# The gMLP front of a two-layer trunk: the v bias moves from VectorE adds into the matmul, and loads and products are reordered

**Trace summary.** The page is one execution under the profiler, slowest core; times in us unless marked ns, Lnnn a source line. Parts: engine busy times, 40 slices in busy tenths (PEclk is TensorE's granted clock), DMA queues, the critical chain, the costliest instruction groups (busy, mean ns, idle before and its releaser), DMA issues.

```text
span 893.3 us, 7888 instructions; the slowest of 8 cores (868.4 to 893.3 us)
## 1 busy us (share of the span) xinstructions
PE 629.2 (70%) x2714; PEld 284.9 (32%) x2714; DVE 505.2 (57%) x1120; ACT 219.7 (25%) x446; POOL 408.9 (46%) x430
## 2 busy tenths in 40 slices
PE   6889899957687776867676666768983556455565
PEld 2447775542242322424232222224540002001001
DVE  4589998476447373563827456342544736437443
ACT  4367845120212111120201212012321201202101
POOL 1111910056456555464565555542017555555651
PEclk9999999977898999999999999899896558555557
DMA  8999978999999999999999999998959999999995
GB/s 237 323 334 333 332 269 271 277 266 314 318 322 321 325 320 325 308 315 326 321 326 314 323 319 320 323 319 256 341 175 301 333 310 319 294 314 315 324 326 184
DMA packets 62079, 272.32 MB, mean 305 GB/s; under 512 B 7172, under 2 KB 7428, under 8 KB 57688
## 3 DMA queue, kind: packets, MB, share of 16 engines
q0 software_dynamic: 55856, 202.99, 70.7%
q1 hardware_dynamic: 6184, 68.83, 24.2%
HBM read 271.27 MB, written 0.26 MB: 304 GB/s over the span
## 4 chain that ended last, share of the span: by engine, by line
DMA 56%; PE 19%; DVE 15%; issue 4%; POOL 4%; ACT 1%; SPq 0%; POOLq 0%; DVEq 0%; ACTq 0%
DMA arena<-in_v_table,arena 37%; DMA arena<-in_u_table,arena 14%; PE acc L1135 7%; DMA raw<-in_stream 6%; DVE wsp L602 4%; PE acc L1026 4%; POOL arena L369 2%; DVE arena L813 2%; POOL arena L377 1%; PE bank L1080 1%; PE bank L1224 1%; PE bank L1156 1%; PE bank L996 1%; DVE junk L779 1%; DVE junk L782 1%
## 5 line engine op out<-in xcount | busy, mean ns | idle before, releaser
L1135 PE MATMUL acc<-arena 128*128 128x512 f32 (+1 forms) x768 | 384.4, 770 | 228.1 <-DMA arena<-in_v_table,arena 205.5
L813 DVE SCALAR_TENSOR_TENSOR arena<-arena,mid 128x1024 f32<-128x1024 f32 x192 | 231.0, 1219 | 237.5 <-DMA arena<-in_u_table,arena 237.5
L377 POOL DMA_INDIRECT arena<-in_v_table,arena x192 | 181.4, 945 | 205.6 <-PE acc L1135 178.9
L1135 PEld LDWEIGHTS acc<-arena 128*128 128x128 f32 (+1 forms) x768 | 116.6, 201 | 489.1 <-issue 412.3
L369 POOL DMA_INDIRECT arena<-in_u_table,arena x192 | 182.1, 948 | 179.6 <-DVE arena L784 115.6
L530 ACT ACTIVATE arena<-arena 128x4 f32<-128x4 f32 x48 | 9.9, 206 | 408.8 <-DVE arena L813 408.8
L602 DVE TENSOR_TENSOR wsp<-raw,wsp 128x2048 bf16<-128x2048 f32 x36 | 86.0, 2419 | 21.4 <-ACT wsp L413 21.4
L413 ACT CAST wsp<-raw 128x2048 bf16<-128x2048 f32 x36 | 66.7, 1897 | 50.1 <-DMA raw<-in_stream 36.8
L971 PE MATMUL mid<-wsp,arena 128*128 128x512 bf16 x144 | 39.0, 433 | 8.0 <-ACT wsp L413 5.2
L540 ACT ACTIVATE arena<-ident,arena 128x128 f32<-128x128 f32 x128 | 40.8, 389 | 7.9 <-DVE arena L823 7.9
L823 DVE SCALAR_TENSOR_TENSOR arena<-arena,routing 128x4 f32<-128x4 f32 x48 | 10.7, 224 | 54.1 <-ACT arena L530 54.1
(11 more groups left out here) (216 smaller groups left out, 506.9 us busy)
## 6 DMA issues: line engine op xcount, KB each, us to landing
raw<-in_stream SPq DMA_DIRECT2D x25, 2048.0 KB, 17.9
wsp<-in_stream SPq DMA_DIRECT2D x4, 2048.0 KB, 16.2
arena<-in_u_table,arena POOLq DMA_INDIRECT x192, 17.1
arena<-in_v_table,arena POOLq DMA_INDIRECT x192, 16.5
raw<-in_stream SPq DMA_DIRECT2D x2, 1024.0 KB, 10.8
wsp<-in_stream SPq DMA_DIRECT2D x2, 1024.0 KB, 10.3
arena<-in_v_bias SPq DMA_DIRECT2D x1, 1280.0 KB, 24.2
xres<-in_x_main SPq DMA_DIRECT2D x1, 512.0 KB, 4.5
```

Of the source, the lines that this page charges most:

```text
L377: pool.indirect_dma_start(v_rows[g % V_RING], None, v_tables[layer], bass.IndirectOffsetOnAxis(ap=expert[:, r, k:k + 1], axis=0)) \
L813: nc.vector.scalar_tensor_tensor(u_rows[g % U_RING], u_rows[g % U_RING], 1.0, mid[:, :], ALU.mult, ALU.mult, accum_out=dots[:, r, k:k + 1] ...
L1135: mm = nc.tensor.matmul(dst, weights, v_rows[g % V_RING][:, 512 * half:512 * half + 512], start=g == 0, stop=g == last)
```

**Timings so far.**

- time, median of 3 runs: 884.78 us (884.74 to 891.67)
- span of the profiled execution, slowest core: 893.3 us (cores 868.4 to 893.3)
- busy share PE, DVE, ACT, POOL: 70%, 57%, 25%, 46%
- HBM read: 271.27 MB, 304 GB/s over the span
- chain that ended last: DMA 56%, PE 19%, DVE 15%
- first v product; last gMLP product done: 14.6 us; 171.6 us
- chunk 5 in its raw buffer: 59.8 us
- chain of waits in the front: transfers to 59.8 us, VectorE to 111.8 us (one v chunk's bias adds 0.69 + 0.43 + 0.43 us), then TensorE to 171.6 us

**Computes.**

```python
def chunk_gmlp(h, w_in, b_in, ln_g, ln_b, w_s, b_s, w_out, b_out):
    z = jax.nn.gelu(h @ w_in + b_in)                  # h: (1, 512, 1024), w_in: (1024, 6144)
    u, v = z[..., :GMLP_HALF], z[..., GMLP_HALF:]     # 3072 each
    v = layernorm(v, ln_g, ln_b)
    v = v.reshape(B, S // 128, 128, 8, 384)
    w = w_s * mask[None]                              # chunk-causal, 128 x 128 in each of 8 groups
    v = jnp.einsum('gij,bnjgc->bnigc', w, v) + b_s.T[None, None, :, :, None]
    y = u * v.reshape(B, S, GMLP_HALF)
    return y @ w_out + b_out

# layer 0: x += chunk_gmlp(rmsnorm(x)); x += peer_layer(rmsnorm(x))
# layer 1: x += window_sink_attention(rmsnorm(x)); x += peer_layer(rmsnorm(x))
# peer_layer: 8 heads pick 16 of 16384 experts for each token, whose rows are gathered from two tables
```

**Patch.**

- The v bias is loaded as three rows of float32 by GpSimd's queue. GpSimd splits them into three bf16 rows, each the rest that the rows above it leave, in pieces of 512, 512 and 2048 columns.
- After a v chunk's products, a matmul with three rows of ones adds the three bias rows into the bank; two more do so for the 64 positions before. VectorE's adds and the broadcast load (two transfers) are gone, and Gelu reads PSUM.
- Chunk 0 is loaded and cast in four quarters, with x_prev loaded behind the second.
- GpSimd's loads of the mixing matrices, keys and a row wait for chunk 5, not chunk 2. The spread of b_s and the row sums' products go behind v chunk 0 and u chunk 0; GpSimd's two passes for mix_add go group by group.
- In `mix` the main products of two tiles are issued, then the two products of 64 rows, one on each half of the rows.

```diff
-            sp.dma_start(xe, x_prev).then_inc(sem("xe_loaded"), 16)
-            sp.dma_start(spread_row[:, :], b_s).then_inc(sem("bs_loaded"), 16)
             for c in range(NSPLIT):
                 if c >= RAW:
                     sp.wait_ge(lo_done, 2 * (c - RAW + 1))
                 if c == 0:
 
-                    sp.dma_start(raw[0][:, 0:CH // 2], stream[0, :, 0:CH // 2]).then_inc(sem("first_half_loaded"), 16)
-                    sp.dma_start(raw[0][:, CH // 2:CH], stream[0, :, CH // 2:CH]).then_inc(raw_loaded[0], 16)
+                    for q in range(QUARTERS):
+                        at = slice(CH // QUARTERS * q, CH // QUARTERS * (q + 1))
+                        loaded = sem(f"quarter_loaded{q}") if q < QUARTERS - 1 else raw_loaded[0]
+                        sp.dma_start(raw[0][:, at], stream[0, :, at]).then_inc(loaded, 16)
+                        if q == 1:
+                            sp.dma_start(xe, x_prev).then_inc(sem("xe_loaded"), 16)
                 else:
                     sp.dma_start(raw[c % RAW][:, :], stream[c]).then_inc(raw_loaded[c % RAW], 16)
-                if c < 2:
-
-                    at = slice(0, 512) if c == 0 else slice(512, HALF)
-                    sp.dma_start(vbias[:, at], v_bias[at].partition_broadcast(P)).then_inc(sem(f"vbias_loaded{c}"), 16)
+                if c == 1:
+                    sp.dma_start(spread_row[:, :], b_s).then_inc(sem("bs_loaded"), 16)
...
+            def bias_pieces():
...
+                pool.wait_ge(sem("vbias_loaded"), 16)
+                for n, at in enumerate((slice(0, 512), slice(512, 1024), slice(1024, HALF))):
+                    done = 7 * n
+                    for m in range(2):
+                        nc.gpsimd.tensor_copy(bias_part[:, at], bias_rest[:, at]).then_inc(sem("bias_split"), 1)
+                        pool.wait_ge(sem("bias_split"), done + 3 * m + 1)
+                        nc.gpsimd.tensor_scalar(bias_part[:, at], bias_part[:, at], row_at[0:3, m:m + 1], None, ALU.mult) \
+                            .then_inc(sem("bias_split"), 1)
+                        pool.wait_ge(sem("bias_split"), done + 3 * m + 2)
+                        nc.gpsimd.tensor_tensor(bias_rest[:, at], bias_part[:, at], bias_rest[:, at], ALU.subtract) \
+                            .then_inc(sem("bias_split"), 1)
+                        pool.wait_ge(sem("bias_split"), done + 3 * m + 3)
+                    nc.gpsimd.tensor_copy(bias_rows[:, at], bias_rest[:, at]).then_inc(sem("bias_split"), 1)
+                pool.wait_ge(sem("bias_split"), 21)
...
+            pool.dma_start(bias_rest, v_bias.partition_broadcast(3)).then_inc(sem("vbias_loaded"), 16)
...
-            pool.wait_ge(raw_loaded[2], 16)
+            bias_pieces()
+            pool.wait_ge(raw_loaded[1], 32)
...
-                    if c < 2:
-                        dve.wait_ge(sem(f"vbias_loaded{c}"), 16)
-                    else:
-                        split_lo(c + 2)
-                    dve.wait_ge(sem("v_mm"), c + 1)
-                    nc.vector.tensor_tensor(vm[:, 512 * c:512 * c + 512], mids[c % 2], vbias[:, 512 * c:512 * c + 512],
-                                            ALU.add).then_inc(sem("v_biased"), 1)
-                    dve.wait_ge(split_used, c + 1)
-                    for z in range(2):
-                        at = slice(OWN * z, OWN * z + OWN)
-                        nc.vector.tensor_tensor(ve[at, c, :], pb[4 + c % 2][at, 0:256],
-                                                vbias[at, 512 * c + 256 * z:512 * c + 256 * z + 256],
-                                                ALU.add).then_inc(sem("v_biased"), 1)
-                    if c < 2:
-                        split_lo(c + 2)
+                    split_lo(c + 2)
                     if c:
                         v_stats(c - 1)
...
                 if c >= 2:
-                    pe.wait_ge(sem("v_biased"), 3 * (c - 1))
+                    pe.wait_ge(sem("v_gelu"), 2 * (c - 1))
...
+                if c < 3:
+                    pe.wait_ge(sem("ones_bf_ready"), 1)
+                    pe.wait_ge(sem("bias_split"), 7 * (c + 1))
+                mm = nc.tensor.matmul(bank, ones_bf[0:3, :], bias_rows[:, 512 * c:512 * c + 512], start=False, stop=True)
                 mm.then_inc(sem("v_mm"), 1)
...
+                for z in range(2):
+                    at = 512 * c + 256 * z
+                    mm = nc.tensor.matmul(bank_e[OWN * z:OWN * z + OWN, 0:256], ones_bf[0:3, 0:OWN], bias_rows[:, at:at + 256],
+                                          start=False, stop=True)
                 mm.then_inc(split_used, 1)
...
-                for f in range(4):
-                    ft, z = 4 * c + f, f // 2
-                    g = ft // FT_GROUP
-                    rows_ = slice(OWN * z, OWN * z + OWN)
-                    nc.tensor.matmul(mix_bank(c, f), vm[:, P * ft:P * ft + P], wm[:, g, :], start=True, stop=False)
-                    mm = nc.tensor.matmul(mix_bank(c, f), ve[rows_, c, P * (f % 2):P * (f % 2) + P], wp[rows_, g, :],
-                                          start=False, stop=True)
+                for pair in ((0, 2), (1, 3)):
+                    for f in pair:
+                        ft = 4 * c + f
+                        nc.tensor.matmul(mix_bank(c, f), vm[:, P * ft:P * ft + P], wm[:, ft // FT_GROUP, :],
+                                         start=True, stop=False)
+                    for f in pair:
+                        g, z = (4 * c + f) // FT_GROUP, f // 2
+                        rows_ = slice(OWN * z, OWN * z + OWN)
+                        mm = nc.tensor.matmul(mix_bank(c, f), ve[rows_, c, P * (f % 2):P * (f % 2) + P], wp[rows_, g, :],
+                                              start=False, stop=True)
                 mm.then_inc(sem("mix_mm"), 1)
```

More of the change, by code:

```diff
@@ L41 @@
 NSPLIT = NV + NU + NOUT
-ROWSUM_AFTER = 4
+QUARTERS = 4
 D_Q0, D_KV, D_Q, D_WO, D_Q1 = 0, 4, 5, 7, 9
@@ L86, in build @@
         ones = sb("ones", [P, P])
+        ones_bf = sb("ones_bf", [P, P], BF16)
+        row_at = sb("row_at", [P, 2])
         iota16 = sb("iota16", [P, TOPK])
@@ L116, in build @@
         u_T = a.take(HALF).rearrange("p (f t) -> p f t", f=FT)
-        vbias = a.take(HALF)
-        mix_add = vbias.rearrange("p (f t) -> p f t", f=FT)
+        mix_add_flat = a.take(HALF)
+        mix_add = mix_add_flat.rearrange("p (f t) -> p f t", f=FT)
         wm = a.take(1024).rearrange("p (g i) -> p g i", g=GROUPS)
@@ L124, in build @@
         heT = [a.take(256, BF16).rearrange("p (k t) -> p k t", k=KT) for _ in range(2)]
+        y_at = a.at
         yf = [a.take(512) for _ in range(2)]
@@ L133, in build @@
         heTf = vm[:, D:D + 512].rearrange("p (k t) -> p k t", k=KT)
+        bias_rest = mix_add_flat[0:3, :]
+        bias_part = vm[0:3, HALF // 2:HALF].bitcast(BF16)
+        bias_rows = arena[0:3, y_at:y_at + HALF // 2].bitcast(BF16)
         a = Area()
@@ L226, in parts, with hi_seen @@
             return [w[:, 0:CH // 2].bitcast(BF16), w[:, CH // 2:CH].bitcast(BF16)]
+        def hi_seen(c, h):
+            return 2 * (h + 1) if c == 0 else QUARTERS + 2 * (c - 1) + h + 1
         def mix_bank(c, f):
@@ L304, in _ @@
         def _(pool):
+            def bias_pieces():
+                nc.gpsimd.memset(ones_bf[:, :], 1.0).then_inc(sem("ones_bf_ready"), 1)
+                nc.gpsimd.memset(row_at[:, :], 1.0).then_inc(sem("row_at"), 1)
+                for n in range(2):
+                    pool.wait_ge(sem("row_at"), n + 1)
+                    nc.gpsimd.affine_select(out=row_at[:, n:n + 1], in_=row_at[:, n:n + 1], pattern=[[0, 1]],
+                                            compare_op=ALU.is_ge, fill=0.0, base=-1 - n,
+                                            channel_multiplier=1).then_inc(sem("row_at"), 1)
+                pool.wait_ge(sem("row_at"), 3)
+                pool.wait_ge(sem("vbias_loaded"), 16)
[12 more added lines that the diff above has]
+                pool.wait_ge(sem("bias_split"), 21)
             pool.dma_start(cols[:, :], columns).then_inc(sem("cols_loaded"), 16)
+            pool.dma_start(bias_rest, v_bias.partition_broadcast(3)).then_inc(sem("vbias_loaded"), 16)
             nc.gpsimd.memset(ident[:, :], 0.0).then_inc(sem("pool_chain"), 1)
@@ L334, in _ @@
             pool.wait_ge(sem("bs_ready"), 2)
-            pool.wait_ge(sem("v_biased"), 3 * NV)
             sums = [rowsum[:, g, :].unsqueeze(1).broadcast_to([P, FT_GROUP, P]) for g in range(GROUPS)]
@@ L340, in _ @@
                 nc.gpsimd.tensor_tensor(mix_add[:, ft, :], sums[g], gain, ALU.mult).then_inc(sem("mix_add_scaled"), 1)
-            for g in range(GROUPS):
-                ft = slice(FT_GROUP * g, FT_GROUP * (g + 1))
                 pool.wait_ge(sem("mix_add_scaled"), g + 1)
@@ L407, in split_hi, with first_quarter @@
                 for h in halves:
-                    if c == 0 and h == 0:
-                        act.wait_ge(sem("first_half_loaded"), 16)
-                    else:
```

(66 more changed lines are left out.)

**Estimate beforehand.** The prediction took TensorE to bound the gMLP front, with the retrieval starting when it is done. Its terms, 6 + 3.5 + 1.5 - 2 = 9 us won, less half a microsecond, gave 876.3 us, range 869.5 to 884 us.

**Effect.** New time over old: 1.0208, so slower.

The changed kernel takes 906.52 us (median of 4 runs, 903.3 to 928.36), the kernel before 888.22 us beside it. The ratio is 1.0208, with a 95% interval from 1.0158 to 1.0258: about 18 us slower. The ratio leaves out slow runs such as that of 928.36 us, whose cores 4 to 7 showed a lower clock. The slowest core is core 5 in both profiled executions (893.3 us before, 902.0 us after), so the two traces are read on that core.

A forecast was written before the change was run, and what follows sets the result against it.

The forecast's parts named there:

- What bounds the kernel: In the gMLP front, TensorE all but sets the end, about 171 us, and the retrieval starts when it is done.
- The step that failed: On GpSimd, splitting the bias takes seven passes over 3072 elements, 30 us, in time for the third chunk at 40 us.
- its strongest rival: The bias split on GpSimd takes 63 us and stalls the kernel to about 905 us; chance of slower by over 1%: 0.11.
- The likely case: The bias split on GpSimd runs at the copy and subtract rates nearby, 2.34 us for 1024 elements, 30 us in all.
- The v stage: TensorE's waits for ScalarE's casts and VectorE's bias adds in the v products shrink, 6 us won.
- the 5 to 8 us forecast: Without the broadcast bias and with the mixing loads behind chunk 5, weight chunks 1 to 5 land 5 to 8 us earlier.
- Hardly earlier: TensorE's first products, at 14.6 us before, start hardly earlier, as x_prev lands behind two quarters.
- The bias products: Six added bias products on TensorE cost about 0.33 us each, 2 us in all.
- The u stage: VectorE loses three bias adds of 1.55 us, so TensorE's waits near 110 to 120 us go, 3.5 us won.
- The pairing: Mixing products of 64 rows overlap on different array halves, saving up to 12 times 0.21 us, counted as 1.5 us.
- the forecast's sum: Over the gMLP front, 6 + 3.5 + 1.5 - 2 = 9 us won, less half a microsecond for the unseen.

**Why the kernel was slower, and where the prediction failed.**

**The main cause.** GpSimd splits the v bias into three bf16 rows in 21 instructions, which took 58.7 us, from 12.1 to 70.7 us. TensorE needed the last piece at 49.3 us, stood for 21.5 us, and then ran at a reduced clock for 2.4 us more. With only that split replaced by a cast of one row to bf16, and all else of the change kept, the ratio went from 1.0208 to 0.9919. The whole gMLP ended 18.0 us later than before (189.6 against 171.6 us), and the timed median rose by the same amount (906.52 against 888.22 us).

**What bounds the kernel: held.** The forecast said that TensorE sets the end of the gMLP and that the retrieval follows one for one. It did, in both directions: 18 us later gave 2.1%, and with only the pairing of the mixing products added to the kernel before, the gMLP ended 7.0 us earlier (average of the eight cores; 8.3 us on core 5) and the time fell by 0.9%. The closest pair are two kernels run side by side, the change with one cast for the split and the change with x_prev loaded first: 24.8 us apart at the end of the gMLP on their slowest cores, 24.4 us apart in their spans.

**The step that failed: that the split would be ready for the third chunk at about 40 us.** The split was sized at 30 us, all seven passes over the 3072 columns at the rates of a copy and a subtraction, and took 58.7 us. Two things were wrong with that.

- The multiply by a value of each partition had no row of its own in the trace of before, and was counted like a copy, at 1 ns for each column, by this row of the kernel before:

```profile
59.83 1.03 POOL L328 COPY arena<-arena 64x1024 f32<-64x1024 f32 x1 [19.82 <-DMA arena<-in_mix_prev]
```

  It is the dearest pass: 1.57 us for 512 columns when VectorE is idle, against 0.60 us for a cast and 1.15 us for a subtraction. The last piece of 2048 columns has such rows too, in stretches in which VectorE was idle: 1.88 us for the cast, 4.07 us for the subtraction, and 5.43 us for the multiply, this one on core 0:

```profile
59.29 5.43 POOL L333 TENSOR_SCALAR arena<-arena,row_at 3x2048 bf16<-3x2048 bf16 x1
```

  Added up, as an estimate, the 21 instructions are 39 us of undisturbed work, 17 us of it in the multiplies, where the forecast had 6. With the 1.4 us between them the split would have ended at about 53 us, and TensorE, ready at 49.3 us, would still have waited 3 to 4 us.
- The other 18 us or so come with VectorE's work beside it. While VectorE split weights, the same multiply of 512 columns took 5.59 us. VectorE lost too. Its timeline in the changed kernel, beside the split and behind it:

```profile
50.20 9.13 DVE L647 TENSOR_TENSOR wsp<-raw,wsp 128x2048 bf16<-128x2048 f32 x2
...
87.34 4.49 DVE L647 TENSOR_TENSOR wsp<-raw,wsp 128x2048 bf16<-128x2048 f32 x2 [0.68 <-ACT wsp L446]
```

The same two subtractions took 9.13 us beside GpSimd's passes and 4.49 us alone, 2.25 us each. The times fit two engines that take turns: GpSimd's subtraction ended at 53.28 us, one subtraction of VectorE then takes until 55.5 us, GpSimd's cast (1.88 us alone) until 57.4 us, where 57.18 us was measured, and VectorE's second until 59.4 us, where 59.33 us was measured. In the same way each of the two multiplies of 2048 columns took 5.43, 7.35 or 9.47 us on every one of the eight cores (within 0.01 us), steps of about 2 us, near the length of one subtraction of VectorE. The Trainium skill's page "SBUF — State Buffer", section "Who interferes with whom", states that a VectorE instruction with two inputs in SBUF contends with a GpSimd instruction that reads SBUF, and that such contention is an exclusive lock in which the order of issue decides who blocks. By that rule, the trace agrees: the turns just worked out end within 0.3 us of the rows. No run kept the split and took VectorE's work away, so how the 21.5 us divide between the two is worked out from rows and not shown by a run.

The forecast had named this outcome as its strongest rival, with 63 us for the split and about 905 us for the kernel (58.7 and 906.5 us measured), and gave it too little weight, 0.11 for a slower kernel. That its 63 us came so near is partly luck: it priced the subtractions as the dear passes, at 5.2 ns for each column, and they took 2.0 to 4.3 ns, while the multiplies, at 2 ns in the rival, took 3.0 to 10.9 ns. The likely case took the rates of rows beside which VectorE did little, although the only dear GpSimd rows in its view, 1.98 us for 384 columns, were those that ran beside a busy VectorE.

**The v stage: 6 us forecast, 5.5 us measured on core 5, 1.3 us on the average of the cores.** With the bias split cut to one cast, the v chunks ended at 75.6 us on core 5; before they ended at 79.6 us with 1.8 us of row sums among them. That is 2.2 us sooner although 3.3 us of bias products had come in, so 5.5 us of idle time went. The eight cores together show less: the v chunks ended at 77.1 us on the average, against 76.8 us before, which with the same two terms makes 1.3 us. Core 5, from which the forecast was made, was the latest of the eight before. The chunks did come sooner, by more than the 5 to 8 us forecast: ScalarE's casts of chunks 2 to 4 started at 28.1, 35.2 and 42.2 us instead of 37.1, 44.2 and 52.1 us. But the first v product came at 17.6 us, not 14.6 us: x_prev, loaded behind two quarters, landed at 12.9 us, and ScalarE and VectorE take it in order ahead of the main rows' casts. "Hardly earlier" was in fact 3 us later, on core 5 and on the average (17.9 against 14.9 us). Moving x_prev back did not pay either (0.9947 with the cast, 1.0216 with the split), as the next wait, the Gelu queued behind a cast, took its place.

**The bias products: 2 us forecast, 3.3 us measured** (0.32 + 0.23 us between starts, six times). The forecast had left out the second figure, the products for the 64 positions before.

**The u stage: 3.5 us forecast, 4.7 us measured** on core 5 with the one cast (75.6 to 104.8 us with 1.8 us of row sums, against 79.6 to 111.8 us), 4.0 us on the average. Part of it was lost again: a wait of 2.0 us for VectorE that the kernel before had at its first mixing product (at 111.8 us) came back at the third mix, where TensorE needs a bank that VectorE must first read, and TensorE ran slow behind it:

```profile
116.41 0.49 PE L1036 MATMUL mid<-arena 128*128 128x128 f32 x2 [2.01 <-DVE arena L681]
...
119.06 3.77 PE L1051 MATMUL acc<-bias_row,ones 1*128 1x512 f32 x4
122.76 7.96 PE L1058 MATMUL acc<-wsp,arena 128*128 128x512 bf16 x24
```

These two groups took 1.98 and 5.35 us in the kernel before, 4.4 us less (granted clock 0.60 in 120 to 130 us); seven of the eight cores show it, with 3.7 to 4.6 us. The kernel before was not free of this either: behind its own wait of 2.0 us its next 96 products took 7.03 instead of 5.53 us on core 5. What was given back in all shows in the stretch from the first mixing product to the end of the gMLP, on the average of the cores: 61.4 us before, 54.0 us with the pairing alone, and 57.6 us with the change and one cast. Against the pairing alone that is 3.6 us more.

**The pairing: 1.5 us forecast, 7.2 us measured.** The mechanism was right and its size was wrong: the forecast took 0.21 us for a product of 64 rows, which is one of the two instructions that it is made of; a product was 0.41 us, so that side by side twelve times 0.41 us, or 4.9 us, go, and the rest comes from the main products, which became shorter too. With the pairing alone the ratio was 0.991 (0.9877 to 0.9944), and with the whole change but the long split 0.9919: the rest of the change nets nothing that these runs can tell from zero. The ends of the gMLP say the same, 162.7 and 163.8 us on the average of the cores. Which of its parts gain and which lose beyond the terms above was not tried one by one. So it is luck that, with the cast in place of the split, the gMLP on core 5 ended 8.8 us earlier, near the 9 us of the forecast's sum: the pairing gave 5.7 us more than forecast, and the returned wait of 2.0 us, the 4.4 us of slow clock behind it and 1.3 us more of bias products took it back. On the average of the cores the gMLP ended 5.8 us earlier.

**What to carry to other kernels.**

Work that is moved to an idle engine off the path joins the path on the day its consumer comes: price each of its passes by a row of the same operation under the same neighbours, and where no row exists, let the dear case set the forecast. Preparing three partitions is no small work when each has 3072 columns: GpSimd's subtraction took 2.0 to 2.2 ns for each column on 3 partitions, and its two-input operation of the kernel before 2.3 ns on 64 (2.34 us for 1024 columns), so here the time went by the columns. Here 21 short instructions outlasted three chunks of weights. When waits are removed at one place, look at which queue is next, and put products of 64 rows that lie on different halves of the rows next to each other.

**What the runs showed of the hardware.**

- GpSimd's multiply of bf16 by one value of each partition ran at 3.1 ns for each column (1.57 us for 512; 2.7 ns, or 5.43 us, for 2048), the cast at 1.2 ns and the two-input subtraction at 2.2 ns, with VectorE idle. The Trainium skill's page "GPSIMD Engine Reference", section "4.1 Engine selection", puts one-input operations at roughly line rate and two-input ones at half of VectorE's speed; here the multiply was slower than the two-input subtraction, and the measurement decides.
- Beside VectorE's two-input subtractions GpSimd's multiply of 512 columns took 3.6 times as long (5.59 against 1.57 us), and two of VectorE's subtractions twice as long (9.13 against 4.49 us).
- Four float32 mixing products of 128 columns take 0.96 us in place of 1.56 us when the two of 64 rows stand side by side on different halves of the rows and different banks.
- A stop of 21.5 us left TensorE at half clock (granted 0.50 in 60 to 70 us), and the next 48 products took 5.19 us instead of 2.81. With the one cast, a wait of 2.0 us was followed by a clock of 0.60 and 4.4 us of loss on core 5, and by 3.7 to 4.6 us of loss on seven cores; with x_prev first as well, the same wait of 2.01 us (core 1) was followed by full clock (5.35 us for the first output group), so a short wait doesn't always bring it.
- The rows fit GpSimd and VectorE taking turns, instruction by instruction, beside each other: the multiply of 2048 columns on GpSimd took 5.43, 7.35 or 9.47 us on the eight cores, in steps of about one VectorE subtraction (2.25 us alone).
